# A hybrid mixer and mixture-of-experts block: order of late weight loads, top-8 routing, output projection in five parts, first gather by pairs

**Profiler page.** The page is one execution under the profiler, slowest core; times in us unless marked ns, Lnnn a source line. Parts: engine busy times, 40 slices in busy tenths (PEclk is TensorE's granted clock), DMA queues, the critical chain, the costliest instruction groups (busy, mean ns, idle before and its releaser), DMA issues.

```text
span 1000.4 us, 13093 instructions
## 1 busy us (share of the span) xinstructions
PE 862.2 (86%) x4745; PEld 532.4 (53%) x4745; DVE 375.3 (38%) x901; ACT 314.4 (31%) x574; POOL 63.8 (6%) x106
## 2 busy tenths in 40 slices
PE   3999999999999999999899999587555755799796
PEld 2578786868686868688666443223121121334431
DVE  2466675758484848571124734100001010010102
ACT  6373737373746465550004111101010010101202
POOL 1020202011111111110000000000000000000000
PEclk9999999999999999999899999988777887799999
DMA  9956263636363645339973999999999999999995
GB/s 369 323 139 200 85 189 94 189 94 189 94 187 96 172 111 157 95 84 389 351 291 121 384 427 388 428 428 426 428 427 429 428 428 428 427 427 428 427 422 216
DMA packets 126802, 285.46 MB, mean 285 GB/s; under 512 B 6864, under 2 KB 101296, under 8 KB 113200
## 3 DMA queue, kind: packets, MB, share of 16 engines
q1 hardware_dynamic: 125536, 283.30, 75.7%
q10 hardware_dynamic: 1232, 1.70, 0.5%
HBM read 283.91 MB, written 1.06 MB: 285 GB/s over the span
## 4 chain that ended last, share of the span: by engine, by line
PE 64%; DMA 26%; issue 3%; SPq 2%; DVE 2%; ACT 2%; POOL 1%; ACTq 1%; DVEq 0%; POOLq 0%
PE bank L551 35%; DMA arena<-in_w 23%; PE bank L857 11%; PE bank L868 3%; PE bank L768 3%; DMA arena<-in_w_proj_b 3%; PE bank L878 1%; SPq L464 1%; PE bank L844 1%; PE bank L584 1%; PE bank L641 1%; PE bank L896 1%; PE bank L658 1%; PE bank L667 1%; PE bank L622 1%
## 5 line engine op out<-in xcount | busy, mean ns | idle before, releaser
L551 PE MATMUL bank<-arena 128*128 128x256 f32 (+3 forms) x1792 | 404.3, 383 | 7.5 <-DMA arena<-in_w_proj_b 5.4
L551 PEld LDWEIGHTS bank<-arena 128*128 128x128 f32 x1792 | 300.8, 192 | 92.0 <-issue 55.9
L857 PE MATMUL bank<-arena 128*32 128x512 f32 (+1 forms) x1024 | 159.7, 673 | 70.9 <-DMA arena<-in_w 70.7
L857 PEld LDWEIGHTS bank<-arena 128*32 128x32 f32 (+1 forms) x1024 | 45.5, 129 | 182.6 <-issue 107.4
L1638 DVE TENSOR_TENSOR arena<-arena,bank 128x512 f32<-128x512 f32 x10 | 10.3, 1031 | 240.9 <-PE bank L857 240.9
L868 PE MATMUL bank<-arena 128*32 128x512 f32 (+1 forms) x512 | 78.0, 653 | 25.8 <-DMA arena<-in_w 25.0
L1187 ACT ACTIVATE arena<-bank 128x512 f32<-128x512 f32 x10 | 6.0, 597 | 194.1 <-PE bank L857 194.1
L1647 DVE TENSOR_TENSOR arena<-bank,arena 128x512 f32<-128x512 f32 x20 | 13.7, 691 | 128.1 <-PE bank L868 128.1
L868 PEld LDWEIGHTS bank<-arena 128*32 128x32 f32 (+1 forms) x512 | 21.8, 126 | 74.6 <-issue 46.4
L1191 ACT ACTIVATE arena<-bank 128x256 f32<-128x256 f32 x10 | 3.8, 383 | 142.5 <-PE bank L921 142.5
L1351 DVE SCALAR_TENSOR_TENSOR arena<-arena 128x512 f32<-128x512 f32 x56 | 42.0, 751 | 1.7
(11 more groups left out here) (306 smaller groups left out, 888.8 us busy)
## 6 DMA issues: line engine op xcount, KB each, us to landing
arena<-in_w SPq DMA_DIRECT2D x90, 2048.0 KB, 26.0
arena<-in_w_in SPq DMA_DIRECT2D x72, 512.0 KB, 7.1
arena<-in_w_mod SPq DMA_DIRECT2D x11, 2048.0 KB, 8.4
arena<-in_w SPq DMA_DIRECT2D x8, 1024.0 KB, 14.0
arena<-in_w_proj_a SPq DMA_DIRECT2D x8, 512.0 KB, 8.0
arena<-in_w_proj_b SPq DMA_DIRECT2D x8, 512.0 KB, 7.3
arena<-in_w_out SPq DMA_DIRECT2D x2, 2048.0 KB, 10.9
arena<-in_w SPq DMA_DIRECT2D x8, 512.0 KB, 20.4
```

The source lines that it names most:

```text
L551: i = mm(dst, w(k), rhs(k), start=k == 0, stop=k == KT - 1)
L857: i = mm(acc[w * b:w * b + w, :], xg[:, k, w * b:w * b + w], wtile(kind, b, u)[:, k, :], start=k == 0, stop=k == KT - 1)
```

**Old kernel.**

| what | value |
|---|---|
| median of 3 runs | 1002.83 us (1000.53 to 1004.6) |
| profiled execution, its own time | 1002.13 us |
| its span in the profile | 1000.4 us |
| mean granted TensorE clock | 0.947 |
| TensorE matmul busy | 862.2 us (86%) |
| VectorE busy | 375.3 us (38%) |
| ScalarE busy | 314.4 us (31%) |
| moved by DMA | 285.46 MB, mean 285 GB/s |

**Reference program.**

```python
# mixers: RG-LRU heads and HGRN2 heads on 256 latent tokens, then:
def branch_merge(ya, ay, yb, og, ga, gb, w_proj_a, w_proj_b, w_out):
    pa = (ya * gelu(ay)) @ w_proj_a
    pb = (yb * silu(og)) @ w_proj_b
    return (sigmoid(ga) * pa + sigmoid(gb) * pb) @ w_out

def hier_moe(h, w_rg, b_rg, w_re, b_re, w1, w3, w2):
    pg, gi = top_k(softmax(t @ w_rg + b_rg), 1)              # 1 of 4 groups
    e_sel = (t @ w_re + b_re)[the 8 experts of group gi]
    pe, ei = top_k(softmax(e_sel), 2)                        # 2 of 8 experts
    cw = scatter(pg * pe / sum(pe))                          # per token, 32 experts
    for e in range(32):
        y += cw[:, e] * ((silu(t @ w1[e]) * (t @ w3[e])) @ w2[e])

x = x + m[2] * branch_merge(...)
x = x + m[5] * hier_moe(rmsnorm(x) * norm2_g * (1 + m[4]) + m[3])
out = rmsnorm(x, final_g)
```

**Patch.** SyncE issues the projection weights of blocks 4 and 5 ahead of the first two expert loads, and those of blocks 6 and 7 ahead of the third; `final_g` is loaded behind expert load 8. The eighth ring slot is now the memory of the gates, free once `merged` is complete, and the slot over `w_out` comes ninth; `xn`, `x1T` and a scratch tile move to make this possible. The last quarter of the output projection is two parts of 256 columns. The choice of the two experts uses one top-8 instruction instead of two maxima with masking; exact weights of the two are computed after the expert order is known. The first gather signals after every two blocks instead of four, and four filler matmuls between become one.

```diff
-RING = tuple(SLOT * i for i in (2, 3, 4, 5, 0, 1, 6)) + (A_T, 7 * SLOT, A_HT)
+RING = tuple(SLOT * i for i in (2, 3, 4, 5, 0, 1, 6, 7)) + (A_T, A_HT)
...
+        OUT_PARTS = [(0, 0, 512, 4, 6), (0, 512, 512, 5, 7), (1, 0, 512, 0, 2), (1, 512, 256, 1, 3), (1, 768, 256, 4, 1)]
...
-        junk2 = at(A_GB, 2, D)
-        xn = at(A_MG, 2, D)
-        x1T = at(A_GA, KT, T)
+        junk2 = head_tab[:, 0:F]
+        xn = [at(A_T + 10240, D), at(A_MG + D, D)]
+        x1T = at(A_HT, 2, KT, P)
...
                 if n == 7:
-                    sp.wait_ge(S("wo_mm"), 4)
+                    for b_ in range(2):
+                        sp.wait_ge(S(f"merged_out{b_}"), KT // 2)
                 if n == 8:
+                    sp.wait_ge(S("wo_mm"), len(OUT_PARTS))
+                if n == 9:
                     sp.wait_ge(S("rt_mm"), 3)
-                    sp.wait_ge(S("ssq_out"), 8)
-                if n == 9:
                     sp.wait_ge(S("xn_out"), 2)
...
             sp.wait_ge(S("gb_mm"), this(HEADS - 1))
+            proj_loads(4)
+            proj_loads(5)
             fetch(0)
             fetch(1)
-            proj_loads(4)
-            proj_loads(5)
-            fetch(2)
             proj_loads(6)
             proj_loads(7)
+            fetch(2)
             fetch(3)
             for t in range(2):
                 sp.dma_start(xr[:, t, :], x_cm[32 * t:32 * t + 32]).then_inc(S("xr_in"), 16)
-            sp.dma_start(fin_g, final_g[None, :].to_broadcast([P, D])).then_inc(S("xr_in"), 16)
 
             for n in range(4, len(LOADS)):
                 fetch(n)
+                if n == 8:
+                    sp.dma_start(fin_g, final_g[None, :].to_broadcast([P, D])).then_inc(S("xr_in"), 16)
...
-            def w_out_half(t, hf, first=0, end=KT):
+            def w_out(part, first=0, end=KT):
+                t, c0, wide, to, _ = OUT_PARTS[part]
                 for k in range(first, end):
-                    if (t, hf) == (0, 0) and k >= KT - 2:
+                    if part == 0 and k >= KT - 2:
                         pe.wait_ge(S(f"merged_out{k % 2}"), KT // 2)
-                    i = mm(bank[(4, 0)[t] + hf][:], merged[:, k, P * t:P * t + P],
-                           wo[:, k, 512 * hf:512 * hf + 512], start=k == 0, stop=k == KT - 1)
+                    i = mm(bank[to][:, 0:wide], merged[:, k, P * t:P * t + P], wo[:, k, c0:c0 + wide],
+                           start=k == 0, stop=k == KT - 1)
                 if end == KT:
                     i.then_inc(S("wo_mm"), 1)
 
...
-            w_out_half(0, 0)
-            w_out_half(0, 1)
+            w_out(0)
+            w_out(1)
 
             pe.wait_ge(S("rt_prep"), 1)
             pe.wait_ge(S("rg_out"), this(HEADS - 1, 1))
             mm(bank[2][:, 0:NG + NE], ones[:, 0:P], w_sum, start=True, stop=True).then_inc(S("rt_mm"), 1)
-            w_out_half(1, 0)
-            turn_x1(0, 0)
-            turn_x1(0, 1)
-            w_out_half(1, 1, 0, 2)
+            w_out(2)
+            turn_x1(0)
+            turn_x1(1)
+            w_out(3, 0, 4)
             pe.wait_ge(S("rt_prep"), 2)
             pe.wait_ge(S("x1T_out"), 2)
             logits(0, 0, KT)
-            w_out_half(1, 1, 2, 6)
-            turn_x1(1, 0)
-            w_out_half(1, 1, 6, KT)
+            w_out(3, 4, KT)
+            turn_x1(2)
+            w_out(4)
 
             sel = rt[:, 5]
             pe.wait_ge(S("sel_out"), 1)
             mm(bank[7][:, 0:NE], before[:], sel[:, 0, :], start=True, stop=True).then_inc(S("rank_mm"), 1)
+            turn_x1(3)
+            pe.wait_ge(S("x1T_out"), 3)
+            logits(1, 0, 2)
+            turn_x1(4)
+            logits(1, 2, 4)
+            pe.wait_ge(S("x1T_out"), 4)
+            logits(1, 4, 6)
+            pe.wait_ge(S("x1T_out2"), 1)
+            logits(1, 6, KT)
             mm(bank[5][:, 0:NE], ones[:, 0:P], sel[:, 0, :], start=True, stop=False)
             mm(bank[6][:, 0:NE], ones[:, 0:P], sel[:, 0, :], start=True, stop=False)
-            pe.wait_ge(S("x1T_out"), 3)
-            logits(1, 0, 2)
-            turn_x1(1, 1)
-            logits(1, 2, 4)
-            pe.wait_ge(S("x1T_out2"), 1)
-            logits(1, 4, KT)
 
             first_banks = [bank[4], bank[2], bank[7], bank[3]]
 
-            def gather_first(t, half):
-                for kt in range(4 * half, 4 * half + 4):
-                    i = mm(first_banks[kt // 2][:, P * (kt % 2):P * (kt % 2) + P], xn[:, t, P * kt:P * kt + P],
+            def gather_first(t, two):
+                for kt in range(2 * two, 2 * two + 2):
+                    i = mm(first_banks[two][:, P * (kt % 2):P * (kt % 2) + P], xn[t][:, P * kt:P * kt + P],
                            hot[:, t, :], start=t == 0 and kt % 2 == 0, stop=t == 1, skip_group_check=True)
                 return i
 
             pe.wait_ge(S("hot_first"), 1)
             pe.wait_ge(S("xn_out"), 1)
-            gather_first(0, 0)
-            gather_first(0, 1)
-            idle_work(4)
+            for two in range(4):
+                gather_first(0, two)
+            idle_work(1)
...
             pe.wait_ge(S("hotc"), 2)
             pe.wait_ge(S("xn_out"), 2)
+            for two in range(4):
+                gather_first(1, two).then_inc(S("mx_first"), 1)
             for half in range(2):
-                gather_first(1, half).then_inc(S("mx"), 1)
+                pe.sem_inc(S("mx"), 1)
...
 
-            for n in range(2):
-                act.wait_ge(S("rt_sub"), n + 1)
-                src_ = rt_g[:, :, 1, :] if n == 0 else rcol[:, 6, :]
-                A(src_, src_, ACT.Exp).then_inc(S("rt_exp"), 1)
-
             act.wait_ge(S("mod_in"), 48)
             for half in range(2):
-                act.wait_ge(S("mx"), this(0, half))
+                act.wait_ge(S("mx_first"), 2 * half + 1)
                 for k in range(2):
                     kt = 4 * half + k
                     i = A(xg[:, kt, :], bank[(4, 7)[half]][:, P * k:P * k + P], ACT.Identity,
                           scale=mod_pk[:, 1, kt:kt + 1], bias=mod_pk[:, 0, kt:kt + 1])
                 i.then_inc(S("xgc"), 1)
+            for n in range(2):
+                act.wait_ge(S("rt_sub"), n + 1)
+                src_ = rt_g[:, :, 1, :] if n == 0 else rcol[:, 6, :]
+                A(src_, src_, ACT.Exp).then_inc(S("rt_exp"), 1)
 
...
                 link(first_of(group(0), group(3), group(2)))
-                link(ts(group(0), group(3), 1.0, BIG, ALU.subtract, ALU.mult))
-                link(tt(row(0).rearrange("p (g e) -> p g e", g=NG), lg[:, t, NG:].rearrange("p (g e) -> p g e", g=NG),
-                        group(0).unsqueeze(2).to_broadcast([P, NG, EPG]), ALU.add))
-                link(dve.tensor_reduce(C(3), row(0), AX.X, ALU.max))
-                link(tt(row(1), row(0), C(3).to_broadcast([P, NE]), ALU.is_equal))
-                link(first_of(row(1), row(3), row(2)))
-                link(stt(row(0), row(3), -3 * BIG, row(0), ALU.mult, ALU.add))
-                link(dve.tensor_reduce(C(4), row(0), AX.X, ALU.max))
-                link(tt(row(1), row(0), C(4).to_broadcast([P, NE]), ALU.is_equal))
-                done(tt(C(6), C(4), C(3), ALU.subtract), "rt_sub")
-                link(first_of(row(1), row(4), row(2)))
+                link(dve.copy_predicated(row(0).rearrange("p (g e) -> p g e", g=NG),
+                                         group(3).bitcast(u32).unsqueeze(2).to_broadcast([P, NG, EPG]),
+                                         lg[:, t, NG:].rearrange("p (g e) -> p g e", g=NG)))
+                link(dve.max(top[:, t, :], row(0)))
+                second = top[:, t, 1:2].to_broadcast([P, NE])
+                tt(row(1), row(0), second, ALU.is_equal)
+                tt(C(5), top[:, t, 0:1], top[:, t, 1:2], ALU.is_gt)
+                done(tt(C(6), top[:, t, 1:2], top[:, t, 0:1], ALU.subtract), "rt_sub")
+                link(tt(row(3), row(0), second, ALU.is_gt))
+                link(dve.tensor_tensor_scan(row(2), ones[:, 0:NE], row(1), C(5), ALU.mult, ALU.add))
+                link(stt(row(4), row(2), 2.0, row(1), ALU.is_le, ALU.mult))
                 tt(row(5), row(3), row(4), ALU.add).then_inc(S("sel_out"), 1)
...
                 tt(row(5), row(3), row(4), ALU.add).then_inc(S("sel_out"), 1)
                 dve.wait_ge(S("sel_out"), t + 1)
 
             def ranks(t):
                 dve.wait_ge(S("rank_mm"), t + 1)
                 link(stt(rt_w[:, 2, t, :], bank[(7, 5)[t]][:, 0:NE], 1.0, rt[:, 5, t, :], ALU.add, ALU.mult))
-                w = P // 2
-                for e in range(2):
-                    i = stt(hot[:, t, w * e:w * e + w], slot_no[:, 0:w], 1.0,
-                            rt_w[:, 2, t, e:e + 1].to_broadcast([P, w]), ALU.add, ALU.is_equal)
-                i.then_inc(S("hotc" if t else "hot_first"), 1)
-
-            residual(0, 0)
-            residual(0, 1)
+                n, w = 2, P // 2
```

(146 more changed lines are left out.)

4 lines of the change are left out of this document (2 added, 2 removed).

**Effect.** Run time went down by 1.0%.

| what | before | after |
|---|---|---|
| median, same chip | 1002.40 us | 992.76 us |
| ratio to before, 95% interval | | 0.9899 (0.9886 to 0.9913) |
| span of the profiled execution | 1000.4 us | 991.9 us |
| first expert matmul | 552.88 us | 544.63 us |
| from there to the end | 447.5 us | 447.3 us |

The change made the kernel 9.6 us (1.0%) faster. All of it was gained before the first expert matmul. From the first expert matmul to the end the two profiled executions differ by only 0.2 us.

A forecast was written before the change was run, and what follows sets the result against it. Until experts free ring slots, TensorE and the router's VectorE steps bind; from about 629 us, DMA does. Savings of 8.0 (5.4 and 2.6), 1.5, 1.0 and 0.7 us sum to 11.2, less 1 us for overlap: 992.5 us, range 988 to 998.

The forecast's parts named there:

- four savings: Between 446 and 553 us: projection wait and half clock, narrower last output part, shorter choice, earlier gather copies; sum 11.2 us.
- wait and half clock: Projection block 4: no queueing behind expert loads saves the 5.4 us wait and about 2.6 us of half clock.
- What is cut ahead of the experts reaches the end: Time cut from the chain between 446 and 553 us moves every later load forward by as much, if queues follow.
- The exact weights: Computed later on VectorE, they add about 1.5 us there, under the first expert unit's 14 us of matmuls.
- The half clock: Behind the wait for projection block 4, a window held 12 matmuls instead of 25; removing this saves about 2.6 us.
- The narrower last part: Last output part half as wide: the 4.1 us from last residual to router's first step falls by an estimated 1.5 us.
- The shorter choice: Router's choice of experts, 4.0 us in steps of about 0.2 us: some five drop out, saving 1.0 us.
- the gather by pairs: Rank to first expert matmul, 3.3 us: copies start after two blocks, saving 0.7 us.
- steps that hide behind another: Allowance on the summed savings for overlapping steps: 1 us taken off.
- The eighth ring slot: Idle queues near 530 us, about 17 us: the slot lets 2 MB (about 5 us) in, so queues can follow.
- The way to the other side: Router pauses halve the clock, doubling the first expert matmuls' 14 us: about 1006 us; chance of slower 0.04.

**Why the prediction was right, and where a term missed.**

The prediction said 992.5 us, with a range of 988 to 998; measured were 992.76 us against 1002.40 before, a ratio of 0.9899 (0.9886 to 0.9913). Three of its four savings came about as it said. One, worth 0.7 us, did not, and that the number came within 0.3 us is in part luck.

**The main cause** is the order of the weight loads. Before, the weights of projection block 4 stood in the queue behind two expert loads; TensorE waited 5.4 us for them and then ran at half clock. Loaded first, they arrive in time: the projection took 55.63 us instead of 63.91, 8.28 us less, where wait and half clock had been put at 8.0. That is most of the 10.84 us saved between the projection's start and the first expert matmul. With the old order put back into the changed kernel, the wait of 5.4 us returned and the kernel was only 2.2 us faster than before (ratio 0.9974, 0.9964 to 0.9983). The new order by itself, in the kernel before, gave 8.3 us (ratio 0.9921, 0.9907 to 0.9935) with two small filler matmuls in the router, and 5.3 us (0.9942, 0.9925 to 0.9959) without them. `final_g` kept its old place in both of these, so moving it is not needed for the gain.

**What is cut ahead of the experts reaches the end.** The prediction argued that the chain runs through TensorE and the router until the experts free the ring slots, so that every later load moves forward. From the first expert matmul to the end the kernel took 447.5 us before and 447.3 us after. The exact weights, which VectorE now finishes at about 555.2 us, did not lengthen the first unit's matmuls: the first 64 records took 13.97 us in both. This step held.

**The half clock is a cost beside the wait.** The prediction took 2.6 us for it, from a window of 5 us with 12 matmuls instead of 25. Filler matmuls in the wait of the kernel before, with nothing else changed, kept the clock up: the 128 matmul records behind it took 27.6 to 27.9 us instead of 30.5, and six fillers made the kernel 2.3 us faster (ratio 0.9979, 0.9970 to 0.9987). The cost is 2.6 to 2.85 us. The granted clock had fallen to 0.50, the 1.2 GHz level, after TensorE had stood still. By the Trainium skill, "TensorE: Matmul & The Clock Gate", section "What's actually happening", the throttled state is the default and activity releases the throttle. The trace of the kernel before agrees: 0.50 from 480 to 485 us, right behind the pause, 0.97 in the next 5 us of matmuls and 1.00 from 490 us on.

**The narrower last part** was put at 1.5 us and gave 1.36: from the last residual to the router's first step 2.75 us instead of 4.11. **The shorter choice** was put at 1.0 us and gave 1.11: 2.88 us instead of 3.99, in 15 VectorE steps instead of 19. Together they are nearly all of the 2.54 us that the changed kernel with the old order still saved on its way to the first expert matmul. Neither was tried alone; the stages of the traces tell them apart.

**The step that failed is the gather by pairs.** By signalling after every two blocks it was to start the copies earlier and so save 0.7 us between the ranks and the first expert matmul. The copies did start earlier: on ScalarE 1.89 us behind the start of the rank step instead of 2.41. But the stage took 3.26 us instead of 3.33, a gain of 0.07 us. The reason can be read from the chain. The gather's 16 matmul records take about 1.94 us on TensorE in either grouping, and the first expert matmul stands behind the last of them on the same engine. Before, they ended at about 552.7 us (550.75 and 1.94) and the first copies at 552.77; the expert matmul came at 552.88. So TensorE's own matmuls held the expert matmul back to within 0.1 us of where the copies did, and starting the copies earlier could save no more than that. The prediction credited the copies' earlier start in full and left out TensorE's own work.

**The sum and the luck in it.** The terms added up to 11.2 us; the traces show 10.84, with 0.63 less from the gather, 0.14 less from the narrower part, 0.28 more from the projection and 0.11 more from the choice. The prediction took off 1 us for steps that hide behind another. Only the gather did, and it accounts for 0.63 of that. In the times 9.64 us are left of the 10.84, and in the profiled executions 8.5, as the changed kernel entered the projection 2.59 us later there. Its granted clock was 0.93 in the first 50 us, against 0.97 before, which the change does not touch. That 992.5 us came within 0.3 us of the measured median is therefore in part luck.

**The eighth ring slot did nothing for the time.** The prediction named it as the reason why the queues can follow, not as a gain. It put the stretch without traffic at about 17 us; windows of 1 us show 20, from about 522 to 542 us. The queues can follow without the slot: with the first load into that slot held back until the output projection was done, the queues stood still for some 17 us, and the kernel took 990.45 us against 1001.64 (ratio 0.9887, 0.9871 to 0.9904), no worse than the whole change. The loads are not what binds until the experts have freed slots.

**The way to the other side did not come.** It was that TensorE, with three fillers fewer, would fall to half clock in the router and stay there for the first expert matmuls. In the changed kernel the granted clock was 1.00 from 450 to 600 us and the first 64 records of the experts took 13.97 us as before. The danger was real, though, in a place next to it: with the new order alone the granted clock in the router was 0.50 from about 537 to 543.5 us, and 2.74 of the 8.28 us were lost. With filler in its pauses of 0.54 and 0.41 us the clock was full and the stretch was 8.28 us shorter than before. That the filler did it is likely but not shown: with the same pauses unfilled, the clock fell in two of four kernels profiled once each. The changed kernel shows full clock in the router; its pauses there are 0.22 and 0.18 us. Whether the shorter pauses are what spared it was not tried.

**What to carry to other kernels.**

When an engine's small, urgent load is issued behind large prefetches in one in-order queue, move it ahead, and count the clock behind the wait as well as the wait: here a wait of 5.4 us cost 8.3. Before crediting an earlier start of a copy, ask what its consumer's own engine is still doing; before crediting a filled gap in the DMA queues, find the first point where the loads really bind. A change that shortens one stage can let TensorE's clock fall in the next, so look at the granted clock by windows of the stages behind. Filling short pauses there is worth a try, but take more than one profile before crediting it.

**What the runs showed of the hardware.**

- Pauses of about half a microsecond can go with a fall of the clock, and need not: behind the same two pauses (0.54 and 0.41 us) the granted clock stayed at 1.00 in the kernel before and with twelve fillers, and fell with the new order alone and with six fillers (0.65 to 0.67 in windows of 5 us). What tips it is open. By the Trainium skill, "TensorE: Matmul & The Clock Gate", section "What's actually happening", the monitor runs free of the kernel, so that the number of slow matmuls differs from run to run. The kernels here fit this: the code of the first 50 us is the same in all but names, and the granted clock there was 1.00 in three, 0.97 in four and 0.93 in one, with projections that began at 445.7 to 446.2, 446.7 to 447.1 and 449.2 us.
- A matmul of 512 columns in float32 is two records and 0.86 us here at full clock; counted as 0.43, twelve of them took 10.30 us where 5.2 had been meant. A filler should be sized by the time of one from the same trace.
- A load behind others in the same in-order queue lands later: the slowest of the `w_proj_b` loads took 25.8 us from issue to landing before and 16.3 us after. By the Trainium skill, "DMA: Bandwidth & Descriptors", section "Queues, rings and completion order", each DMA engine consumes its descriptors in ring order. The two figures agree with that.
- On VectorE the instruction that finds the eight largest of 32 per row (128x32, float32) took 0.20 us, about as long as a plain comparison of that size (0.19); the running sum took 0.22 to 0.28. With it in place of two maxima and masking the choice took 2.88 us instead of 3.99.
